# Large SBUF buffers at multiples of 2048 bytes, and value rows 272 floats apart, in a two-layer encoder kernel

## The edit

A block of small tensors is now allocated first, followed by a filler of 320 floats that nothing reads or writes; the buffers after it begin at multiples of 2048 bytes. In the first attention a row of `v_hi` and `v_lo` takes 272 floats of room instead of 258, with the same 258 in use. No instruction is added or taken away, and no size of an operand changes.

```diff
+EDGE = 320
+V_ROW = DV + 16
...
+        consts = sb("consts", [P, NCONST])
+        ident, ones = sb("ident", [P, P]), sb("ones", [P, P])
+        eps_col = sb("eps_col", [P, 1])
+        sel = sb("sel", [100, 36], F32R)
+        den = sb("den", [P, 2, 2])
+        head_sq, head_rstd = sb("head_sq", [P, 2, TT]), sb("head_rstd", [P, 2, TT])
+        own_sq, own_rstd = sb("own_sq", [P, 3, 4]), sb("own_rstd", [P, 3, 4])
+        edge = sb("edge", [P, EDGE])
         raw = [sb(f"raw{i}", [P, SLOT]) for i in range(NRAW)]
         w_hi = [sb(f"w_hi{i}", [P, SLOT], F32R) for i in range(2)]
         w_lo = [sb(f"w_lo{i}", [P, SLOT], F32R) for i in range(2)]
-        consts = sb("consts", [P, NCONST])
-        ident, ones = sb("ident", [P, P]), sb("ones", [P, P])
-        eps_col = sb("eps_col", [P, 1])
         sq, sq_sum, rstd = sb("sq", [P, 2, T]), sb("sq_sum", [P, T]), sb("rstd", [P, T])
         with ExitStack() as r:
             qk_hi = sb("qk_hi", [P, 2, T], F32R, r)
         ht = sb("ht", [P, 2, T])
-        sel = sb("sel", [100, 36], F32R)
-        den = sb("den", [P, 2, 2])
-        head_sq, head_rstd = sb("head_sq", [P, 2, TT]), sb("head_rstd", [P, 2, TT])
-        own_sq, own_rstd = sb("own_sq", [P, 3, 4]), sb("own_rstd", [P, 3, 4])
...
-            v_hi, v_lo = [sb(n, [P, NH, TT, DV + 2], F32R, r) for n in ("v_hi", "v_lo")]
+            v_hi, v_lo = [sb(n, [P, NH, TT, V_ROW], F32R, r) for n in ("v_hi", "v_lo")]
...
-                                 (v_hi[:, h, j, :], v_lo[:, h, j, :]), j == js[0], j == js[-1])
+                                 (v_hi[:, h, j, 0:DV + 2], v_lo[:, h, j, 0:DV + 2]), j == js[0], j == js[-1])
```

## What the kernel has to compute

```python
def _trunk(x, ...):
    for i in range(DEPTH):                      # 2
        h = _rmsnorm(x, norm_mix_g[i])
        if i % N_MIXERS == 0:
            x = x + _mlstm_mixer(h, ...)        # h @ w_in, 4 heads (dk 128, dv 256), both ways, @ w_out
        else:
            x = x + _gla_mixer(h, ...)
        h = _rmsnorm(x, norm_ffn_g[i])
        x = x + _swiglu(h, ffn_w_gu[i], ffn_w_down[i])
    return _rmsnorm(x, norm_final_g)
```

## Where the time went without the edit

| what | value |
|---|---|
| median of 3 runs | 855.4 us |
| the profiled execution's own time | 854.94 us |
| its span (slowest core, core 5) | 853.1 us |
| PE busy (matmul) | 832.0 us, 98%, 3752 instructions |
| PEld busy (weight load) | 676.5 us, 79% |
| DVE, ACT, POOL busy | 467.3, 373.3, 118.1 us |
| mean granted TensorE clock, all cores | 0.995 to 0.998 |
| HBM | 129 GB/s mean over the span |

### Profiler output for the unedited kernel

One profiled execution on the slowest core, in us unless ns is written; L12 is line 12 of the kernel. 1 busy time (PEld: TensorE's weight loads), 2 busy tenths in 40 slices (PEclk: granted clock), 3 DMA queues, 4 the chain that ended last, 5 costly groups with the idle time before them and its releaser, 6 DMA issues.

```text
span 853.1 us, 9397 instructions; the slowest of 8 cores (850.3 to 853.1 us)
## 1 busy us (share of the span) xinstructions
PE 832.0 (98%) x3752; PEld 676.5 (79%) x3752; DVE 467.3 (55%) x625; ACT 373.3 (44%) x494; POOL 118.1 (14%) x129
## 2 busy tenths in 40 slices
PE   8899999999999999999999999999998999899996
PEld 7688878888787888888888888888886888778885
DVE  3773358886563332343332333344458964788985
ACT  4532357776434222231112222233246445787775
POOL 2201044433220011110000111111100010100001
PEclk9999999999999999999999999999999999999998
DMA  7424220004822222223222222210076412899991
GB/s 224 171 88 136 79 81 14 37 1 143 300 101 98 99 99 99 75 71 126 100 99 97 100 80 79 69 69 1 1 230 237 149 57 96 258 333 343 344 342 53
DMA packets 17899, 110.47 MB, mean 129 GB/s; under 512 B 2112, under 2 KB 2624, under 8 KB 5696
## 3 DMA queue, kind: packets, MB, share of 16 engines
q1 hardware_dynamic: 17856, 109.87, 37.7%
HBM read 109.34 MB, written 0.52 MB: 129 GB/s over the span
## 4 chain that ended last, share of the span: by engine, by line
PE 94%; DVE 2%; DMA 2%; ACT 1%; SPq 1%; issue 1%; POOL 0%; ACTq 0%; DVEq 0%
PE bank L335 92%; DMA xT<-in_x 2%; DVE w_lo L1158 1%; SPq L299 0%; PE bank L478 0%; POOL own_lo L1608 0%; PE bank L692 0%; DVE ht L1131 0%; DVE w_lo L1118 0%; ACT w_hi L728 0%; PE bank L590 0%; ACT w_hi L775 0%; PE bank L657 0%; DVE x_own L1557 0%; DVE sq_sum L1125 0%
## 5 line engine op out<-in xcount | busy, mean ns | idle before, releaser
L1118 DVE TENSOR_TENSOR w_lo<-raw,w_hi 128x2048 fp32r<-128x2048 f32 (+1 forms) x98 | 221.7, 2266 | 160.2 <-ACT w_hi L728 159.3
L728 ACT CAST w_hi<-raw 128x2048 fp32r<-128x2048 f32 (+1 forms) x99 | 185.2, 1872 | 110.3 <-PE bank L335 110.2
L335 PE MATMUL bank<-hB_hi,w_hi 128*128 128x512 f32 x392 | 155.3, 396 | 0.0
L335 PE MATMUL bank<-hB_lo,w_hi 128*128 128x512 f32 x392 | 154.7, 395 | 0.0
L335 PE MATMUL bank<-hB_hi,w_lo 128*128 128x512 f32 x384 | 151.5, 395 | 0.0
L919 ACT ACTIVATE silu<-silu 128x512 f32<-128x512 f32 x22 | 13.9, 633 | 171.8 <-DVE silu L1340 171.8
L335 PEld LDWEIGHTS bank<-hB_hi,w_hi 128*128 128x128 f32 x392 | 73.8, 188 | 17.5 <-issue 0.2
L335 PEld LDWEIGHTS bank<-hB_lo,w_hi 128*128 128x128 f32 x392 | 73.8, 188 | 17.3 <-issue 0.2
L335 PEld LDWEIGHTS bank<-hB_hi,w_lo 128*128 128x128 f32 x384 | 72.3, 188 | 16.9
L335 PE MATMUL bank<-hA_hi,w_hi 128*128 128x512 f32 x200 | 80.6, 403 | 5.2 <-DVE w_lo L1158 2.2
L335 PE MATMUL bank<-hA_hi,w_lo 128*128 128x512 f32 x200 | 79.5, 397 | 0.0
(11 more groups left out here) (226 smaller groups left out, 1274.9 us busy)
## 6 DMA issues: line engine op xcount, KB each, us to landing
raw<-in_w SPq DMA_DIRECT2D x95, 1024.0 KB, 6.9
xT<-in_x SPq DMA_DIRECT2D x7, 512.0 KB, 8.8
raw<-in_w SPq DMA_DIRECT2D x6, 256.0 KB, 12.7
raw<-in_w_gate SPq DMA_DIRECT2D x2, 512.0 KB, 8.0
raw<-in_w SPq DMA_DIRECT2D x2, 512.0 KB, 3.5
raw<-in_w SPq DMA_DIRECT2D x4, 128.0 KB, 5.1
xT<-in_x SPq DMA_DIRECT2D x2, 256.0 KB, 4.4
w_a<-in_a SPq DMA_DIRECT2D x1, 512.0 KB, 5.4
```

The source lines that it names most:

```text
L335: return nc.tensor.matmul(out, lhsT, rhs, start=start, stop=stop)
L728: S.copy(w_hi[at][:, 0:w], raw[i][:, 0:w]).then_inc(w_hi_ready, 1)
L1118: V.tensor_tensor(w_lo[at][:, 0:w], raw[i][:, 0:w], w_hi[at][:, 0:w].bitcast(F32), ALU.subtract).then_inc(w_lo_ready, 1)
```

## A guess before measuring

The prediction took TensorE to bound the kernel nearly everywhere. From 855.4 us it took 0 for matmuls and 0.3 us for handovers, giving about 855.1 us, range 849.5 to 857.5.

## Timing with the edit

Change in run time: -1.8%.

The changed kernel takes 841.21 us against 855.62 us for the kernel before on the same chip (medians), 14.4 us less. The others took 839.05 to 841.81 us with the change and 855.38 to 855.96 us before, a ratio of 0.9821 with a 95% interval of 0.9804 to 0.9838, or some 15.3 us. The prediction was 855.1 us, with a range of 849.5 to 857.5.

The account below looks back on a forecast made before the run.

Parts of the forecast that it names:

- TensorE sets the time nearly everywhere, and only its speed can change it: Whole kernel: TensorE busy 832.0 of 853.1 us; no instruction removed, so only the speed of reads or writes can act.
- VectorE's long subtraction: VectorE: 2266 ns for 2048 floats, waiting 160.2 us for ScalarE; a few per cent less would stay off the path.
- Buffers with different starts should differ, yet all show nearly the same excess, so it is independent of the layout: Matmuls on w, hA, hB, a and 258-float rows: the excess of about 9% was taken as independent of layout.
- The excess over the columns' time grows with the columns: Matmuls: 231 to 234 ns against 213 ns for 512 columns, some 117 against 107.5 ns for 258.
- The sum: Whole kernel: 855.4 us less 0 for matmuls and 0.3 for handovers, about 855.1 us.
- the matmuls' term: The matmuls' share of the forecast saving, set to 0 us.
- The way to faster: Part of the 9% comes from starts off 2048: 849 us, or near 794; faster by over 0.2% had chance 0.30.
- The way to slower: Equal places within 2048 bytes collide more, 1 ns per wide matmul: 858.6 us; slower by over 0.2% had chance 0.16.

## Afterwards

### Why the prediction was wrong

The main cause of the measured 14.4 us (15.3 us by the ratio of 0.9821) is the distance in SBUF between the two operands of TensorE. Before, moving and stationary operands lay 384 bytes apart, modulo 2048, which is 128 modulo 256; the change makes it a multiple of 256 everywhere that matters, and a matmul of 512 columns then starts 226.7 ns after the one before it in place of 232.4 ns (440 and 430 steps in a window of 100 us at a granted clock of 1.00). The kernel before with nothing but a filler of 384 bytes between the weights and the activations took 840.76 us, against 841.21 us for the whole change; the changed kernel with 128 bytes put between them took 854.98 us.

- **TensorE sets the time nearly everywhere, and only its speed can change it: right.** PE's busy time fell by 15.2 us and the slowest core's span by 13.1 us. VectorE's long subtraction stayed at 2266 ns.
- **"Buffers with different starts should differ, yet all show nearly the same excess, so it is independent of the layout": this is the step that failed.** The buffers compared did begin at different places, but each matmul pairs a weight buffer with an activation buffer, and those pairs were all 384 bytes apart. One distance had been sampled again and again, and taken for many. The one exception stood in the trace: the third weight buffer, which is at the same place as its partners modulo 2048, had 227.0 ns per matmul beside 231.7 ns in the slot before it. In averages over 36 matmuls of three buffers (8.33 us, 231 ns each beside 233 elsewhere) it hardly showed.
- **The excess over the columns' time grows with the columns: misread.** The 258-column end of it rested on four starts of the value matmuls read as 117 ns apart. Over 14 of them it is 120.0 ns, 12.5 ns over the 107.5 ns of 258 columns at 2.4 GHz. The wide ones had 232.4 - 213.3 = 19.1 ns over, and now have 13.4 ns. So most of the growth from 12.5 to 19.1 ns came not from the width but from the distance, and only those 5.7 ns were to be had.
- **The sum.** It set the matmuls' term to zero; it should have held nearly all of the gain. On core 2, where the stretches of the chain before and after hold equal numbers of matmuls, 148, 192, 226 and 1868 of them take 34.09, 44.84, 41.20 and 435.75 us before and 33.39, 43.61, 40.67 and 425.35 us after: 12.9 us together. With 128 bytes put between weights and activations in the changed kernel they take what they took before, to 0.1 us in sum. Each group of 36 in the last mixer gives 0.13 us more, about 24 matmuls at 5.7 ns; the 12 from the third buffer were fast before.
- **The way to faster that was named** (part of the excess comes from the starts; with a tenth gone 849 us, with all of it near 794 us) was the right kind, but its condition, that starts off a multiple of 2048 cost time, was not: with weights and activations all 1152 bytes past such a multiple the kernel is as fast as the changed one. About three tenths of the excess went, 5.7 of 19.1 ns.
- **The way to slower** (equal places make the reads collide) has the sign wrong: equal places, modulo 256, are the fastest of those tried.
- **Rows of the values 272 floats apart:** with 258 put back the value matmuls keep their 120 ns, the window its 443 matmuls, and two of its three times are 839.62 and 839.67 us; that half of the change does nothing visible.

The Trainium skill, page "TensorE: Matmul & The Clock Gate", section "Step-by-step: what each phase is for", says that the streamed operand and the weight load have read ports of their own, and that "Loading the next tile's weights doesn't steal SBUF read bandwidth from the running matmul." This case's runs do not fit two reads that leave each other alone: the pitch depends on where the one operand lies against the other, 226.7 ns at a multiple of 256 bytes and 232.4 ns 128 bytes off. The measurement decides.

What stays open: that a collision of the two reads is the mechanism is an inference from the dependence on their distance. VectorE, ScalarE, GpSimd and DMA are ruled out as partners (the pitch is the same where they stand still), but no run had matmuls without weight loads. What the remaining 13.4 ns are was not tried either. The first long stretch of matmuls begins at 28.16 to 31.76 us on the eight cores before and at 28.88 to 33.33 us after, for reasons that were not followed up; a comparison of single cores carries this spread, and so the stretches are compared above and not the spans.

### What to carry to other kernels

In a kernel of back-to-back fp32r matmuls with a weight load each, place the buffers that are read together, moving and stationary, a multiple of 256 bytes apart; the absolute place did not matter in those tried (equal places 0, 768 and 1152 bytes past a multiple of 2048), and a filler of 384 bytes was worth 1.8%. Before concluding that a cost is independent of a property, check that the rows compared differ in it: pairs of operands had one distance although the buffers had many places. A pitch is read over many starts, away from breaks, and per buffer, since a ring of three buffers can hide one that is faster. And it is read from the first start to the last: the count of matmuls that overlap a window is one or two more than those that start in it.

### What the runs showed of the hardware that was not expected

The pitch of 512-column fp32r matmuls depends on the distance of the two operands modulo 256 bytes: 226.7 ns at 0 (and at 768 bytes), 228.9 ns with the moving one 64 bytes past the stationary one, 232.4 ns at 128 bytes. It is not symmetric: with the moving one 192 bytes past, 192 matmuls took 44.84 us, as long as at 128 bytes (44.66 us; 44.84 on core 2) and 3% longer than at 0 (43.59 us). After a break the pitch can take up to a dozen matmuls to settle, so a slot of 12 right behind one is no clean measure of it. The duration that the profile gives a weight load did not tell of it (188 ns before and after in the channel mixers); the starts of the matmuls did. The value matmuls of 258 columns, whose rows of 1032 bytes lie at many different distances from their stationary operand, kept 120 ns in the layouts in which they were read (the kernel before, the changed one, and the changed one with rows of 258), so it was not shown at 258 columns that the distance matters.
